# Running the latent attention of the prompt between the expert slots of a two-layer hybrid step (one Trainium2 core)

### What does this kernel compute?

```python
for l in range(DEPTH):                     # DEPTH = 2
    x += even_layer(x) if l % 2 == 0 else mla(x)     # prompt and decode rows apart
    h = rms_norm(x, ffn_norm[l])
    x += peer(h, peer_w_q[l], peer_keys[l], peer_u[l], peer_v[l])
# peer: q = h @ w_q; scores against 2 x 128 keys per head; top 16 of each half,
#       top 16 of the 256 sums -> ids, gates
#       act = gelu(u[ids] . h) * gate;  out = sum over 8 x 16 of act * v[ids]
# mla: z = rms_norm(x) @ w_in -> c_q (384), c_kv (256), k_pe (32)
#      causal softmax over latent keys, values from c_kv, out @ w_out
```

### What does the change do?

`latent_projections` is gone. Its prompt work is done in two rounds by `latent_round`, whose engine programs are generators: each `yield` ends a stage, and `peer_layer` advances all engines' generators by one stage after each group of two slots (`hooked`). Round 0 (tiles 0 and 1, and the decode rows' latents) runs in layer 0's expert layer from n = 16 on, in 93 stages of the 128 there; it can, since tiles 0 and 1 and the decode rows have their expert sums by then. Round 1 (tiles 2 and 3, with the latents of tiles 0 and 1 read back from the output) runs in layer 1's expert layer from n = 0 on, in 101 of the 104 stages before n = 13, where tiles 2 and 3 are normed for routing. A new tile takes 8 stages, a head 3, the output projection 8. The weights of the attention are loaded in pieces by pairs of heads: 256 rows of 512 bytes each for `w_uv` and `w_uk`, 384 rows of 1 KB for `w_qx`, eight times each; then the output weight in four pieces of 1024 rows of 1 KB, two of them held at a time.

`peer_layer` now keeps two heads of `w_q` and keys, not eight, and makes the queries of a head for two tiles at once (`PAIR`, "both"), with the weight as the stationary operand, so that no transposes are needed; the scores of the second tile wait in `s_late`. Each head is so loaded twice a layer, 16 loads of 1 MB and 16 of 128 KB. At the start, heads 0 and 1 are made for tile 0 ("first") and then for tile 1 ("late"). There is one `acc`, so a tile's first slot waits until DVE has added the last tile's sums (`add_to_x`). The decode rows move to follow tile 0 in layer 0. `latent_sample` now loads `w_qx` (3 MB) into the third `past` buffer and makes the decode rows' queries itself, so that its gathers of cache rows start only inside it, the third only after those queries.

```diff
+PAIR = 2 * H_P
...
+
...
-        w_q = sb("w_q", [128, H_P, KC, D_KEY])
-        keysT = sb("keysT", [128, 2 * H_P * N_KEYS])
+        w_q = sb("w_q", [128, HEADS_IN, KC, D_KEY])
+        keys = sb("keys", [128, HEADS_IN, 2, N_KEYS])
...
-        xT = sb("xT", [128, KC, 128])
...
+        xT = sb("xT", [128, KC, 256 + DEC_BATCH])
...
         s = sb("s", [128, 2, N_KEYS])
+        s_late = sb("s_late", [128, H_P, 2, N_KEYS])
...
-        acc = [psum("acc0", [128, D_MODEL]), psum("acc1", [128, D_MODEL])]
-        turn = psum("turn", [128, D_MODEL])
...
+        acc = psum("acc", [128, D_MODEL])
+        q_banks = psum("q_banks", [128, 2, 512])
...
+            steps = att["sync"](sp)
+
+            def load_head(i):
+                sp.dma_start(w_q[:, i % HEADS_IN], w["w_q_heads"][layer, :, i % H_P]).then_inc(w_q_in[i % HEADS_IN], 16)
+                sp.dma_start(keys[:, i % HEADS_IN].rearrange("p c n -> p (c n)"), w["keysT"][layer][:, D_KEY * (i % H_P):D_KEY * (i % H_P) + D_KEY]).then_inc(w_q_in[i % HEADS_IN], 16)
...
+            for n in range(-AHEAD, NW):
+                i = head_of(n + AHEAD)
+                for g in range(GROUPS):
+                    if g == 4 and i is not None and n + AHEAD < NW and i + HEADS_IN < NQ_HEADS:
+                        sp.wait_ge(s_ps, score_no(n + AHEAD + H_P) + 1)
+                        if with_sample(i):
+                            sp.wait_ge(smp_s_ps, i % H_P + 1)
+                        load_head(i + HEADS_IN)
+                    if n >= 0 and hooked(n):
+                        next(steps, None)
+            for _ in steps:
+                pass
...
             xT_out(0)
-            q_out(0)
-            qT_out(0, qT[:])
+            q_out(0, "first")
...
             s_out(1)
+            q_out(0, "late")
+            s_out(H_P)
+            q_out(1, "late")
+            s_out(H_P + 1)
             exps(1)
-            act.wait_ge(unit_in, 16)
...
+                for g in range(GROUPS):
+                    gelu(i + g)
...
+                    if hooked(n):
+                        next(steps, None)
...
+                    dot(first_slot(n) + GROUP * g, x, (2 * g - 12, 2 * g - 11) if last_layer and n == NW - 1 and g >= 6 else ())
+                    if g == 0 and n and n % H_P == 0:
+                        add_to_x(ENDS.index(t) - 1)
+                    if g == 1 and n == PAIR_NORM:
+                        inverse(2, slice(2, NT + 1) if SP == 1 else slice(2, NT))
+                        normalise(2)
+                        normalise(3)
+                        if SP == 1:
+                            smp_normalise()
...
+            def queries(i, part):
+                p, h = divmod(i, H_P)
...
+                lo, hi = columns(i, part)
+                for c in range(2):
+                    for k in range(KC):
+                        last = nc.tensor.matmul(q_banks[:, c, lo:hi], w_q[:, i % HEADS_IN, k, 128 * c:128 * c + 128], xT[:, k, lo:hi], start=(k == 0), stop=(k == KC - 1))
                 last.then_inc(q_ps, 1)
...
             transpose_x(0)
-            for m in range(AHEAD):
-                queries(m)
-                transpose_q(query_no(m))
-                scores(m)
+            for i in range(AHEAD):
+                queries(i, "first")
+                scores(i)
+            transpose_x(1)
+            if SP == 0:
+                smp_transpose_x()
+            for i in range(AHEAD):
+                queries(i, "late")
+                scores(H_P + i)
+                if SP == 0:
+                    smp_scores(i)
             for n in range(NW):
                 m, t = n + AHEAD, n // H_P
-                done = t + (t == NT - 1)
+                head = head_of(m) if m < NW else None
                 if n == SMP_AT:
                     for g in range(H_P // GROUP):
-                        experts(SMP_SLOT + GROUP * g, 3, DEC_BATCH, g == 0, g == H_P // GROUP - 1)
-                if m < NW:
-                    queries(m)
+                        experts(SMP_SLOT + GROUP * g, ENDS.index(NT), g == 0, g == H_P // GROUP - 1)
+                if head is not None:
+                    queries(head, "both")
...
+                    if g == 1 and head is not None:
...
+                    if g == 2 and head is not None:
+                        scores(m + H_P)
...
+                    if n == PAIR_NORM and g == 2:
+                        transpose_x(2)
+                    if n == PAIR_NORM and g == 3:
+                        transpose_x(3)
...
+def latent_round(nc, ctx, w, out, ident, x_sb, smp, rnd, turn, eps, zeroed, acc_used):
...
+    NEW = (0, 1, NT) if rnd == 0 else (2, 3)
...
+    PER_TILE, PER_HEAD = 8, 3
+    FIRST = 1 + PER_TILE * len(ORDER)
+    LEAD = 6
+    HEADS_END = FIRST + LEAD + PER_HEAD * H_C
+    STAGES = HEADS_END + 4 + 10
+    assert STAGES <= 8 * (PAIR if rnd == 0 else PAIR_NORM)
...
+        def load_out(q):
+            sp.wait_ge(o_used, H_C // 2)
+            if q >= W_SLOTS:
+                sp.wait_ge(y_ps, 2 * (q - W_SLOTS) + 2)
+            sp.dma_start(w_out[:, q % W_SLOTS], w["c_w_out"][0].rearrange("(k p) n -> p k n", p=128)[:, :, 256 * q:256 * q + 256]).then_inc(wout_in[q % W_SLOTS], 16)
...
+        for s in range(STAGES):
+            t, step = tile_stage(s)
+            if t in OLD and step == 0:
+                load_old(t)
...
+                load_uv(0)
+                load_uk(0)
+                load_qx(0)
+            for offset, load in ((4, load_uv), (3, load_uk), (1, load_qx)):
+                a = pair_at(s, offset)
+                if a is not None and a + 1 < H_C // 2:
+                    load(a + 1)
+            if s == HEADS_END + 3:
+                for q in range(W_SLOTS):
+                    load_out(q)
...
+        for s in range(STAGES):
+            t, step = tile_stage(s)
+            if s == 0 and rnd == 0:
+                page_rows()
+            if t in NEW and step == 1:
+                turn_rows(t)
+            if t in NEW and step == 2:
+                project(t, 0, 3)
+            if t in NEW and step == 3:
+                project(t, 3, 6)
+            if t in NEW and step == 4:
+                project(t, 6, KC)
+            if t is not None and step == 6:
+                turn_latents(t)
+            if (h := head_at(s, 0)) is not None:
+                scores(h)
+            if (h := head_at(s, 3)) is not None:
+                weighted(h)
+            if (a := pair_at(s, 5)) is not None:
+                values(a)
+            if (a := pair_at(s, 4)) is not None:
+                keys(a)
+            if (a := pair_at(s, 2)) is not None:
+                queries(a)
+            if (h := head_at(s, 2)) is not None:
+                turn_weights(h)
+            if (qi := out_at(s, 0)) is not None:
+                project_out(*qi)
+            yield
...
+            gather_past(0)
...
+            gather_past(1)
             gather_turned(3)
+            pool.wait_ge(qs_ps, 1)
+            gather_past(2)
...
+            pe.wait_ge(wqx_in, 16)
...
+                        last = nc.tensor.matmul(dst, smp["cqT"][:, k, :], src, start=(k == 0), stop=(k == 2))
+            last.then_inc(qs_ps, 1)
+            pe.wait_ge(qn_out, 1)
...
-        peer_layer(nc, w, 0, ident, x_sb)
-        with ExitStack() as odd:
-            smp = sample_buffers(nc, odd)
-            latent_projections(nc, w, out, ident, x_sb, smp)
-            latent_sample(nc, w, ident, x_sb, smp)
-        peer_layer(nc, w, 1, ident, x_sb, out)
+        smp = sample_buffers(nc, ctx)
+        peer_layer(nc, w, 0, ident, x_sb, smp, out)
+        latent_sample(nc, w, ident, x_sb, smp)
+        peer_layer(nc, w, 1, ident, x_sb, smp, out)
```

1452 lines of the change are left out of this document (717 added, 735 removed).

### What did one profiled run look like?

How to read it: one execution, slowest core, us unless ns; L and a number is a source line. 1 busy time by engine, 2 the same in 40 slices (tenths; PEclk the granted TensorE clock), 3 DMA queues, 4 the chain that set the end, 5 groups by cost and what they waited for, 6 DMA issues and landing times. The chain is left out here.

```text
span 3464.7 us, 42057 instructions
## 1 busy us (share of the span) xinstructions
PE 2562.0 (74%) x14369; PEld 981.0 (28%) x14369; DVE 2175.1 (63%) x5252; ACT 1366.9 (39%) x4166; POOL 1264.7 (37%) x1176
## 2 busy tenths in 40 slices
PE   8987776776777667666899896666677677667675
PEld 7643212122222212121454563122222122212220
DVE  4873667766676866664254234677666677766665
ACT  3121444444444543443343122445444444543444
POOL 0211444444444434442001361444444444444442
PEclk9978777787778778776999997777777777778776
DMA  4015999999999999998303596999999999999998
GB/s 164 18 64 209 421 421 419 421 421 418 412 417 416 412 421 419 421 416 358 139 24 134 177 398 272 421 421 420 421 421 415 419 414 419 410 421 418 421 419 344
DMA packets 191267, 1214.05 MB, mean 350 GB/s; under 512 B 24815, under 2 KB 39055, under 8 KB 51013
## 3 DMA queue, kind: packets, MB, share of 16 engines
q0 software_dynamic: 157440, 1137.78, 79.4%
q1 hardware_dynamic: 32317, 72.69, 5.7%
q10 hardware_dynamic: 1296, 0.90, 0.1%
HBM read 1207.29 MB, written 4.46 MB: 350 GB/s over the span
## 5 line engine op out<-in xcount | busy, mean ns | idle before, releaser
L1597 PE MATMUL p_acc<-p_rows,p_diag 64*64 64x512 f32 x8192 | 1487.0, 827 | 786.2 <-ACT p_diag L1186 784.3
L1417 DVE CUSTOM_DVE_ANT_0 p_rows<-p_rows,p_x_n 128x1024 f32<-128x1024 f32 x1024 | 1245.4, 1225 | 783.5 <-DMA p_rows<-in_peer_uv,p_ids 783.2
L1098 POOL DMA_INDIRECT p_rows<-in_peer_uv,p_ids x1024 | 1121.3, 1095 | 1477.7 <-PE p_acc L1597 1319.3
L1597 PEld LDWEIGHTS p_acc<-p_rows,p_diag 64*64 64x64 f32 x8192 | 280.0, 163 | 1825.4 <-ACT p_diag L1186 1731.9
L1180 ACT ACTIVATE p_acts<-p_dots 128x1 f32<-128x1 f32 x1040 | 208.5, 200 | 1037.1 <-DVE p_dots L1417 1032.0
L1186 ACT ACTIVATE p_diag<-p_unit,p_gated 128x64 f32<-128x64 f32 x1024 | 355.9, 348 | 33.5
L1182 ACT ACTIVATE p_gated<-p_acts,p_gates 128x1 f32<-128x1 f32 x1024 | 301.6, 295 | 33.2
L1540 PE MATMUL p_q_bank<-p_w_q,p_xT 128*128 128x256 f32 x1024 | 259.3, 410 | 2.2 <-ACT p_xT L1129 2.2
L1540 PEld LDWEIGHTS p_q_bank<-p_w_q,p_xT 128*128 128x128 f32 x1024 | 205.3, 207 | 109.4 <-issue 77.7
L1152 ACT COPY p_q_rows<-p_q_bank 128x256 f32<-128x256 f32 x68 | 25.2, 370 | 351.4 <-PE p_q_bank L1540 351.4
L1639 POOL DMA_INDIRECT smp_past<-in_cache_rows,smp_row_ids x32 | 30.1, 939 | 238.5 <-PE c_ps L2119 229.0
(11 more groups left out here) (412 smaller groups left out, 2453.9 us busy)
## 6 DMA issues: line engine op xcount, KB each, us to landing
p_w_q<-in_w_q_heads SPq DMA_DIRECT2D x16, 1024.0 KB, 14.7
p_rows<-in_peer_uv,p_ids POOLq DMA_INDIRECT x1024, 15.0
d_turned_c<-in_cache_turned SPq DMA_DIRECT2D x64, 144.0 KB, 6.4
a_w_in<-in_ab_w_in SPq DMA_DIRECT2D x6, 1024.0 KB, 11.7
a_w_in<-in_ab_w_out SPq DMA_DIRECT2D x1, 4096.0 KB
c_arena<-in_c_w_out SPq DMA_DIRECT2D x1, 4096.0 KB, 12.9
smp_past<-in_c_w_out SPq DMA_DIRECT2D x1, 4096.0 KB
a_w_in<-in_ab_w_in SPq DMA_DIRECT2D x4, 1008.0 KB, 21.4
```

The source lines that it names most:

```text
L1098: nc.gpsimd.indirect_dma_start(out=rows[:, slot % RING, :], out_offset=None, in_=w[f"peer_uv{layer}"], in_offset=bass.IndirectOffsetOnAxis ...
L1417: nc.vector.tensor_tensor_reduce(rows[:, k % RING, 0:D_MODEL], rows[:, k % RING, 0:D_MODEL], x, 1.0, 0.0, ALU.mult, ALU.add, dots[:, slot ...
L1597: last = nc.tensor.matmul(acc[done % 2][64 * c:64 * c + 64, 512 * r:512 * r + 512], diag[of, slot // GROUP % 4, j, :], rows[of, (slot + j) ...
```

### How long did it take before?

| what | value |
| --- | --- |
| median of 3 runs | 3467.59 us |
| the profiled execution's own time | 3466.52 us |
| its span, first to last instruction | 3464.7 us |
| PE, DVE, ACT, POOL busy, share of the span | 74%, 63%, 39%, 37% |
| DMA moved over the span | 1214.05 MB, mean 350 GB/s |
| mean granted TensorE clock | 0.801 of full speed |
| expert layers (layer 0, layer 1) | 300 to 1646 us, 2112 to 3465 us |
| MLA of the prompt; decode rows' attention | 1646 to 1932 us; 1932 to 2112 us |

### What did the forecast say?

The prediction took DMA to bound the expert layers. Its terms, -286 + 146 + 22 + 16 + 40 = -62, put the median at 3406 us, with a range of 3345 to 3485 and the forecast's own 3370 to 3450.

### Faster or slower?

Change in run time: -1.6%.

| what | before | after |
| --- | --- | --- |
| median | 3467.7 us (8 runs) | 3410.6 us (8 runs, 3408.3 to 3417.8) |
| ratio | | 0.984, 95% interval 0.983 to 0.985 |
| profiled span | 3464.7 us | 3408.2 us |
| DMA moved | 1214 MB | 1249 MB |
| expert layers | 1346 and 1353 us | 1444 and 1451 us |

The change makes the kernel 57 us faster; 62 were forecast. The busy time by stretch of the kernel after gives the stages, as the earlier trace rows gave them before; the fourth line is a piece of round 1 in which the heads run. The DMA share is the last figure but one.

What follows compares the result with a forecast made beforehand.

Steps and rivals of the forecast that it cites:

- Attention gone, -286: Prompt's attention stage between the expert layers: it goes, barrier and all, -286 us, its arithmetic counted as load on other engines.
- Bytes, +73 a layer: Expert layers: loads added beside the gathers cost their full time, +73 us a layer, +146 in all, bounds 65 and 80.
- Decode rows' stage, +22: Decode rows' stage: all 66 MB now come inside it, 202 us for 180, +22, bounds +11 and +43.
- Start, +8 a layer: Start of each expert layer: the ninth gather comes late and DMA runs dry, +8 us each, +16, bounds 2 and 14.
- The late products ahead of the softmax: Layer start: two late query products before ACT's second `exps`, 6 us and some 2 of copies each, delay DVE's first dot product.
- Stalls in the rounds, +40: Attention rounds in the expert layers: arithmetic hidden in the mean, +40 us for what isn't, bounds 0 and 80.
- Output weight: Output projection of each round: PE waits for chunks of 23 us each, some 12 us a round lost, 24 for both.
- The cover of 12 us: Expert layers: what DVE, ACT and PE lose in one go costs nothing up to about 12 us, given gathers in flight.
- Other bursts: Rounds: query products before an n's slots, and PE's waits for DVE's additions at tile ends and decode rows, 16 us.
- Load of the engines in round 1's heads: Heads of round 1, the tightest place: PE 82%, DVE 85%, ACT 77% of 16.5 us a head, none full.
- (a): Rival for the rounds: everything hides, no stall, 3366 us, or 3339 with low bounds of bytes, start and decode rows; chance 0.17.
- (b): Rival: the rounds set the pace, as engines handing work to each other lengthen the stages by 118 us, 3484 us; chance 0.20.

Runs made afterwards that it cites:

- atonce: The changed kernel with all attention stages of a round run one behind the other at one point, not after each group: 3802.4 us in one run.
- twice: The changed kernel with seven of the eight pieces of `w_uv`, `w_uk` and `w_qx` read a second time each round into idle columns: 3439.9 us, ratio 0.992.
- past_first: The changed kernel with the third gather of cache rows issued once the queries are made, not behind the fourth turned piece: 3412.2 us, ratio 0.984.
- start_act: The changed kernel with ACT making head 1's softmax ahead of the copies of the second late query product: 3408.9 us, ratio 0.983.
- dense: The changed kernel with two attention stages after each group of two slots instead of one: 3541.1 us, ratio 1.022.
- score2: The changed kernel with every score product of the prompt's attention made twice into the same bank: 3407.4 us, ratio 0.983.

### Why was the prediction right, step by step?

**Attention gone, -286: right.** The stage is gone in full, and `atonce` shows that this is cover.

**Bytes, +73 a layer.** The price was right: a row of 512 bytes took 28.8 ns in the trace and one of 1 KB 48.6, for 30.8 and 50.5; the load queue's own time rose by 65 us, and `twice` paid 29 for 31. Its share of the 98 us is 74 of work and 24 of idle time, but that agreement flatters the step. I counted only what loads after the first gather; ahead of it DMA is now idle 25% of 24 us, for 4% before, since two heads are loaded there and not eight. Counted after the first gather, work is 79 us for 73, still inside the bounds of 65 to 80. What is missing is the 11 us by which the gathers' own packets lasted longer beside the loads; no row of before showed that.

**Decode rows' stage, +22: measured +32**, inside its bounds of 11 and 43. The 169 us for the bytes came out. The failed step is the overlap: I put 10 us of the output weight beside the tail, and the tail had none (DMA share 0.05). The tail was 32 us for 40, but 8 us of a hole and 4 at the start came on top. `past_first` shows that the hole is no free room.

**Start, +8 a layer.** Right in that the ninth gather is late, and near in size; wrong in what makes it so. In the windows of 10 us the dry spell after the first gather is 11.3 us in layer 0 and 7.6 in layer 1, 19 for the 16 forecast, and removing it gave 24 us in all. The failed step is "then PE has 16 matmuls for the third head, 2 x 3.62": the product had first to wait 8.0 us for its weight and then took 9.6. I had counted that DMA is busy with these heads, and forgotten that somebody waits for them. The late products ahead of the softmax, which I named as the cause, cost nothing (`start_act`).

**Stalls in the rounds, +40.** Output weight: 12 a round forecast, 9 and 10 idle us measured, 26 us for both when they were removed. A chunk was 23 us by rows served one for one, and took 26.5 and 24.2; the 487 packets of each queue in 10 us show the same. The Trainium skill (DMA: Bandwidth & Descriptors, Queues, rings and completion order) says that an engine drains a whole packet, typically some 9 to 17 descriptors, of one queue before it switches. By the estimate of the prediction that would have made it 13 us, and two rows of the weight for each row of a gather; no run here agrees with either. There are three waits in round 0 (6.5, 8.0 and 3.2 us) and two in round 1, not four each: while PE waits, the ring dries and the next chunk comes nearly alone. The cover of 12 us has to hold against the whole gap between the experts, 14.2 and 16.8 us, and not against the wait of 7.5 and 11.4 alone. Other bursts: 16 forecast, some 4 measured, nearly all in round 0; the query products hide.

**Load of the engines in round 1's heads.** PE, DVE and ACT 82, 85 and 77% forecast, 86, 82 and 69% measured, clock 0.97 (0.9 in round 0). The rivals (a) and (b) are both out: some 23 us of idle DMA in the rounds were real, and the rounds don't set the pace. The point where hiding ends was not tested by the change but by `dense`, where PE needs 11.7 us a head and DMA 9.1: there it is passed.

So the sum came out through errors of both signs: the decode stage 10 too low, the start 3 too low, the bytes after the first gather 12 too low over both layers, the bursts 12 and the output projection 5 too high, and the layers' ends some 5 shorter than taken. That the sum is within 5 us is in part luck: three terms are off by 10 to 12 us and three by less, and they nearly cancel.

Two numbers of the prediction are slips. A record of 128x512 takes 0.43 us (two in a row take 1.02 us, the last of them 0.59), not 213 ns; the 1.5 us for the scores of a head is right with 0.43. And the low bounds of bytes, start and decode rows together give 3366 - 16 - 12 - 11 = 3327 for rival (a), not 3339. Of the signs named, the 35 MB and the length of the layers came; the gap was 212 us for 200 to 205, and the ninth gather came 26.5 us after the eighth, not 20.

### What carries over to other kernels?

When work of compute is moved beside a stage bound by DMA, cost the bytes it brings in full, check each engine's mean load against DMA's time per step, and leave the arithmetic at nothing if all stay below it: here 93% of it hid in full (`score2`) and 129% did not (`dense`, 11.7 us for 9.1); between the two nothing was tested. Then look for each load that an engine waits for in order. If its rows are short, they are served in turn with the large ones, so give it long rows; or give the waiting engine other ready work first. These two edits were worth as much as four fifths of the whole change.

### What did the runs show of the hardware?

The same 1 MB of output weight landed in 6.2 us when no gather ran (`atonce`), in 26.5 and 24.2 us beside gathers with rows of 1 KB (the first and third chunk of round 1), and in 9.3 us beside gathers with rows of 8 KB. The issue lists of `atonce` and of the changed kernel's layer 1:

```profile
r_arena<-in_w_qx SPq DMA_DIRECT2D x8, 384.0 KB, 2.9
r_arena<-in_c_w_out SPq DMA_DIRECT2D x3, 1024.0 KB, 6.2
```

```profile
r_arena<-in_c_w_out SPq DMA_DIRECT2D x4, 1024.0 KB, 25.3
r_arena<-in_w_qx SPq DMA_DIRECT2D x8, 384.0 KB, 13.3
```

The 25.3 is the median of four: the second chunk stood behind the first (38.8 us), the fourth was nearly alone at its end (17.3). The pieces of `w_qx` have 24 rows of 1 KB for each engine, the chunk 64; from 13.3 to 24.2 or 26.5 us, each row more costs about 0.3 us, near the 0.36 of a weight row and a gather row together (an estimate).

The gathers' packets, with the same bytes, took 11 us more in layer 1 beside 23 MB more of other loads. With another 9 MB beside them, in `twice`, they took no more than in the changed kernel (80.7% of 3438.6 us for 81.4% of 3408.2), and with long rows of the output weight 7 us less, so it is not a charge per added byte; what sets it stays open.
